# Layer 1 latent attention with the prompt's keys and values made per head, and three score banks

## The edit

The prompt's keys (`k_nT`) and values (`v_tok`) are made per head from the latent, in the block of the queries. The prompt's scores use `q_nT` with `k_nT` in place of `q_latT` with `cT`, and its results are written to `mergedT` at once. Three score banks and three probability buffers replace two. The samples keep the latent form, with `lat_s` and small products of their own. The block of the value product goes; the output weights load in the block of the memory attention, after its caches. The pages of sequence 2 are fetched in the samples' block, since their buffer is now in `heads_all`. Several tiles of the first block move into `heads_all` as well.

```diff
-        q_latT = sb("q_latent_T", [P, DN_H, 2, T], where=AT1)
+        heads_all = sb("heads_all", [P, DN_H * (T + SEQ) + NC_P * DN_H * P], where=AT1)
+        q_nT, k_nT, v_tok = ...   # views of heads_all: queries, keys, values by token
+        lat_s = sb("samples_latent", [P, DN_H, 2, NS], where=AT1)
...
@@ block of the queries, tensor, after the rope transposes of head h
-                        for a in range(2):
-                            n = 2 * h + a
...
-                            for t, at in HALVES:
-                                ins = TE.matmul(pp[n % 2][:, at], w_ukT[:, h, a * P:(a + 1) * P], q_nT[:, h, t], start=True, stop=True)
-                            ins.then_inc(s_l, 1)
+                        wait_after(pe, s_lk, h - 3)
+                        for a in range(2):
+                            ins = TE.matmul(key_banks[h % 4], w_uk[:, a, h * P:(h + 1) * P], cT[:, a, 0:SEQ], start=(a == 0), stop=(a == 1))
+                        ins.then_inc(s_l, 1)
+                    for c in range(NC_P):
+                        pe.wait_ge(s_lk, (4, DN_H, DN_H + 1, DN_H + 2)[c])
+                        for at in (slice(0, 512), slice(512, DN_H * P)):
+                            for a in range(2):
+                                ins = TE.matmul(pp[(c + 1) % 2][:, at], cT[:, a, c * P:(c + 1) * P], w_uv[:, a, at], start=(a == 0), stop=(a == 1))
+                        ins.then_inc(s_l, 1)
+                    pe.wait_ge(s_uk, DN_H)
+                    for h in range(DN_H):
+                        for a in range(2):
+                            n = 2 * h + a
+                            ins = TE.matmul(pp[2][:, n * NS:(n + 1) * NS], w_ukT[:, h, a * P:(a + 1) * P], q_nT[:, h, SEQ:T], start=True, stop=True)
+                    ins.then_inc(s_l, 1)
@@ prompt's attention
+            AHEAD = 3
+            pr = [sb(f"pr{k}", [P, SEQ], where=cx) for k in range(AHEAD)]
+            score_banks = [pp[0][:, 0:512], pp[0][:, 512:1024], pp[3][:, 0:512]]
...
-                    for b in range(CB):
+                    for b in range(2):
                         fetch_pages(pool, b)
...
-                        for a in range(2):
-                            TE.matmul(pp[0][:, o:o + k], q_latT[:, h, a, tq], cT[:, a, 0:k], start=(a == 0), stop=False)
-                        TE.matmul(pp[0][:, o:o + k], qrT[:, h, tq], krT[:, 0:k], start=False, stop=True).then_inc(s_s, 1)
+                        TE.matmul(q[:, 0:k], q_nT[:, h, tq], k_nT[:, h, 0:k], start=True, stop=False)
+                        TE.matmul(q[:, 0:k], qrT[:, h, tq], krT[:, 0:k], start=False, stop=True).then_inc(s_s, 1)
...
-                        for a in range(2):
-                            for k in range(i + 1):
-                                ins = TE.matmul(pp[2][:, o + a * P:o + (a + 1) * P], c_tok[:, k, a * P:(a + 1) * P], prT[n % 2][:, k, :], start=(k == 0), stop=(k == i))
+                        for k in range(i + 1):
+                            ins = TE.matmul(pp[2][:, o:o + P], v_tok[:, k, h * P:(h + 1) * P], prT[n % 2][:, k, :], start=(k == 0), stop=(k == i))
...
@@ order: TensorE scores(n + AHEAD), turn(n + 1), out(n); ScalarE, which had exp(n + 1) ahead of the copy of unit n:
-                        if n + 1 < len(units):
-                            exp(n + 1)
                         act.wait_ge(s_t, n + 1)
...
                         act.activation(prT[n % 2][:, 0:i + 1, :], pp[1][:, o:o + k].rearrange("p (k t) -> p k t", t=P), ACT.Copy).then_inc(s_e, 1)
+                        if n + 2 < len(units):
+                            exp(n + 2)
@@ VectorE: normalise(n + 1), maximum(n + AHEAD), keep(n - 1)
-                    V.tensor_copy(q_latT[:, h, :, i * P:(i + 1) * P], pp[2][:, o:o + 2 * P].rearrange("p (a t) -> p a t", a=2)).then_inc(s_k, 1)
+                        V.tensor_copy(mergedT[:, h, i * P:(i + 1) * P], pp[2][:, (n % 2) * 512:(n % 2) * 512 + P]).then_inc(s_k, 1)
@@ end of the samples' attention, tensor; VectorE copies the result to mergedT
+                    pe.wait_ge(s_ls, 2)
+                    for h in range(DN_H):
+                        for a in range(2):
+                            ins = TE.matmul(pp[1][:, h * NS:(h + 1) * NS], w_uv[:, a, h * P:(h + 1) * P], lat_s[:, h, a, :], start=(a == 0), stop=(a == 1))
+                    ins.then_inc(s_c, 1)
@@ the block of the value product goes
-                for h in range(DN_H):
...
-                            for a in range(2):
-                                ins = TE.matmul(pp[h % 4][:, at], w_uv[:, a, h * P:(h + 1) * P], q_latT[:, h, a, t], start=(a == 0), stop=(a == 1))
+        def out_weights1(sp):
+            for n in range(2):
+                load(sp, n, f"outb{n}", (slot3(n, 512), w_outb[:, :, n * 512:(n + 1) * 512]))
...
+            memory_attention(1, qmT1, mk1[:], mv1[:], kt1, [pr1[0][:], pr1[1][:]], prT1[:], zq1[:], st1, then_load=out_weights1)
```

More of the change, by code:

```diff
@@ L1412, in _, with memory_attention @@
                     TE.transpose(pp[n % 2][:, 512:512 + NS], rows_o[0:NS, NC_P, n * P:(n + 1) * P], ident[0:NS, 0:NS]).then_inc(s_t, 1)
-        def memory_attention(l, qmT, mkc, mvc, KT, pr, prT, Zq, stat, first=0):
+        def memory_attention(l, qmT, mkc, mvc, KT, pr, prT, Zq, stat, first=0, then_load=None):
             s_in = s_mem_in[l]
@@ L1428, in _ @@
                         load_mem_cache(sp, l, mkc, mvc)
+                    if then_load:
+                        then_load(sp)
                 @block.tensor
@@ L2284, in build @@
         AT1 = ctx.enter_context(ExitStack())
-        q_latT = sb("q_latent_T", [P, DN_H, 2, T], where=AT1)
+        heads_all = sb("heads_all", [P, DN_H * (T + SEQ) + NC_P * DN_H * P], where=AT1)
+        q_nT = heads_all[:, 0:DN_H * T].rearrange("p (h t) -> p h t", h=DN_H)
+        k_nT = heads_all[:, DN_H * T:DN_H * (T + SEQ)].rearrange("p (h t) -> p h t", h=DN_H)
+        v_tok = heads_all[:, DN_H * (T + SEQ):].rearrange("p (c n) -> p c n", c=NC_P)
+        lat_s = sb("samples_latent", [P, DN_H, 2, NS], where=AT1)
         qr_all = sb("q_rope_T", [P, DN_H * T], where=AT1)
@@ L2291, in build @@
         cqT = sb("cq_T", [P, 3, T], where=QX)
-        hT = q_latT[:].rearrange("p h a t -> p (h a t)")[:, 0:DJ * T].rearrange("p (j t) -> p j t", j=DJ)
+        hT = heads_all[:, 0:DJ * T].rearrange("p (j t) -> p j t", j=DJ)
         cos = const("cos").rearrange("p (c f) -> p c f", c=NCH)
@@ L2309, in build @@
             raw1 = sb("kv_raw", [P, NCH, W_KV], where=cx)
-            rawq = sb("cq_raw", [P, NCH, QL], where=cx)
+            rawq = heads_all[:, DJ * T + 3 * D:DJ * T + 3 * D + NCH * QL].rearrange("p (c n) -> p c n", c=NCH)
             sqr = sb("sq1", [P, QL], where=cx)
@@ L2318, in build @@
             pgf = sb("pages_f", [P, DB], where=cx)
[L2319 to L2322, removed]
+            xn_at = [heads_all[:, DJ * T + k * D:DJ * T + (k + 1) * D] for k in range(3)]
+            comb = Combine("combine0", [qr_all[:, k * D:(k + 1) * D] for k in range(3)] + [xn_at[2]])
+            xn = xn_at[0:2]
             n_scaled, n_turned, n_kept = (sem(f"norm1_{m}") for m in ("scaled", "turned", "kept"))
@@ L2471, in _ @@
                     d(V.tensor_tensor(c_tok[:], c_tok[:], bc(g_lat[:], 1, NCH), ALU.mult))
-                    d(V.tensor_tensor(rawq[:], rawq[:], bc(st[:, 1, :], 2, QL), ALU.mult))
+                    d(V.tensor_tensor(rawq, rawq, bc(st[:, 1, :], 2, QL), ALU.mult))
                     rotate(d, kr_tok[:], raw1[:, :, KL:], tmp[:], lambda t: t)
@@ L2489, in build @@
             w_uk = ring[1][:, 0:1536].rearrange("p (a n) -> p a n", a=2)
-            q_nT = sb("q_nope_T", [P, DN_H, T], where=cx)
             qr_raw = ring[1][:, 1536:3456].rearrange("p (c h n) -> p c h n", c=NCH, h=DN_H)
@@ L2493, in build @@
             tmq = sb("qr_tmp", [P, NCH, DN_H, RP // 2], where=cx)
+            key_banks = [pp[k][:, o:o + 512] for k in range(2) for o in (0, 512)]
             s_w, s_n, s_nk, s_r, s_rk, s_d, s_u, s_uk, s_l, s_lk, s_t, s_tk = (
@@ L2534, in _ @@
                         TE.transpose(pp[3][0:RP, SEQ:T], qr_tok[0:NS, NC_P, h, :], ident[0:NS, 0:NS]).then_inc(s_t, 1)
+                        if h == 0:
+                            pe.wait_ge(s_nk, DN_H)
+                        wait_after(pe, s_lk, h - 3)
[10 more added lines that the diff above has]
+                    for h in range(DN_H):
                         for a in range(2):
                             n = 2 * h + a
[L2537 to L2542, removed]
-                            for t, at in HALVES:
-                                ins = TE.matmul(pp[n % 2][:, at], w_ukT[:, h, a * P:(a + 1) * P], q_nT[:, h, t], start=True, stop=True)
-                            ins.then_inc(s_l, 1)
+                            ins = TE.matmul(pp[2][:, n * NS:(n + 1) * NS], w_ukT[:, h, a * P:(a + 1) * P], q_nT[:, h, SEQ:T], start=True, stop=True)
+                    ins.then_inc(s_l, 1)
                 @block.scalar
@@ L2552, in _ @@
```

(122 more changed lines are left out.)

## What the kernel has to compute

```python
q_nope, q_rope = q[..., :QK_NOPE], q[..., QK_NOPE:]
q_rope = apply_rope(q_rope, cos[:, None], sin[:, None])
q_lat = jnp.einsum('blhn,chn->blhc', q_nope, w_uk)
s = einsum('bqhc,bkc->bhqk', q_lat, c) + einsum('bqhr,bkr->bhqk', q_rope, kr)   # * MLA_SCALE
# prompt: causal softmax over its 512 tokens; samples: softmax over 2,048 paged tokens and their own 4
out_lat = einsum('bqhk,bkc->bqhc', p, c)
o = jnp.einsum('blhc,chv->blhv', out_lat, w_uv).reshape(B, L, H * V_HEAD)
mo = memory_attention(qm, mem_k, mem_v)
return jnp.concatenate([o, mo], axis=-1) @ w_out
```

## Baseline

| what | value |
|---|---|
| median of 3 runs | 1743.87 us (1740.88 to 1750.09) |
| profiled execution, span | 1739.1 us (the times list no time of its own for it) |
| TensorE matmul busy | 1475.6 us, 85% of the span |
| VectorE busy | 617.6 us, 36% |
| ScalarE busy | 384.5 us, 22% |
| DMA | 328.99 MB, mean 189 GB/s |
| block with the queries, from the trace | 1038.4 to 1083.5 us |
| prompt's attention | 1084.5 to 1173.5 us |
| samples' attention | 1174.2 to 1282.6 us |
| value product | 1283.6 to 1296.4 us |
| memory attention | 1297.3 to 1339.1 us |

### Profiler output for the unedited kernel

How to read it: one execution, slowest core, us unless ns; L and a number is a source line. 1 busy time by engine, 2 the same in 40 slices (tenths; PEclk the granted TensorE clock), 3 DMA queues, 4 the chain that set the end, 5 groups by cost and what they waited for, 6 DMA issues and landing times. The chain is left out here.

```text
span 1739.1 us, 23072 instructions
## 1 busy us (share of the span) xinstructions
PE 1475.6 (85%) x9105; PEld 1003.8 (58%) x9105; DVE 617.6 (36%) x1410; ACT 384.5 (22%) x996; POOL 226.5 (13%) x227
## 2 busy tenths in 40 slices
PE   6999869899988886998886799999977977998880
PEld 3788756799966445554442566666655454554440
DVE  3455412456356114132111643445523141231114
ACT  2244203344422110111011212223413010111111
POOL 0000011111141001222221100001100001222213
PEclk9999969899976997999897899999988987999995
DMA  9611270000054527899995510403432466999984
GB/s 315 181 73 73 72 154 0 1 1 2 9 194 147 218 78 274 329 384 384 396 400 205 190 62 5 177 1 122 182 142 102 168 239 229 378 393 401 397 314 175
DMA packets 106935, 328.99 MB, mean 189 GB/s; under 512 B 19189, under 2 KB 59997, under 8 KB 81951
## 3 DMA queue, kind: packets, MB, share of 16 engines
q1 hardware_dynamic: 90546, 275.43, 43.1%
q0 software_dynamic: 15040, 47.74, 7.7%
q10 hardware_dynamic: 1248, 4.46, 0.6%
HBM read 301.46 MB, written 41.84 MB: 197 GB/s over the span
## 5 line engine op out<-in xcount | busy, mean ns | idle before, releaser
L1948 PE MATMUL pp<-ring,uT 128*64 128x256 f32 x1728 | 231.0, 410 | 35.6 <-issue 25.3
L1948 PEld LDWEIGHTS pp<-ring,uT 128*64 128x64 f32 x1728 | 124.4, 141 | 132.7 <-issue 65.9
L559 PE MATMUL pp<-uT,ring 128*128 128x272 f32 x576 | 135.2, 393 | 0.9 <-PEq L359 0.9
L559 PEld LDWEIGHTS pp<-uT,ring 128*128 128x128 f32 x576 | 108.0, 190 | 22.2 <-issue 1.0
L1630 PE MATMUL pp<-ring,uT 128*128 128x512 f32 x256 | 113.5, 606 | 4.2 <-PEq L135 4.2
L1969 PE MATMUL pp<-ring,uT 128*64 128x512 f32 x432 | 103.2, 598 | 1.2 <-ACT uT L1999 1.2
L1993 ACT ACTIVATE uT<-pp 128x128 f32<-128x128 f32 x64 | 17.7, 277 | 380.0 <-PE pp L1948 380.0
L1987 DVE COPY uT<-pp 128x128 f32<-128x128 f32 x64 | 18.6, 291 | 233.0 <-PE pp L1958 233.0
L2124 POOL DMA_INDIRECT expert_rows<-uT,row_of_slot x64 | 64.7, 1011 | 246.0 <-ACT uT L1999 242.2
L1630 PEld LDWEIGHTS pp<-ring,uT 128*128 128x128 f32 x256 | 49.7, 195 | 66.8 <-issue 66.8
L1936 PE MATMUL pp<-consts 64*128 64x64 f32 x512 | 70.3, 281 | 18.3 <-DMA consts<-normed_rows,token_of_slot 18.3
(11 more groups left out here) (603 smaller groups left out, 2483.7 us busy)
## 6 DMA issues: line engine op xcount, KB each, us to landing
ring<-in_w_exp_gate SPq DMA_DIRECT2D x54, 1024.0 KB, 21.3
ring<-in_w_exp_up SPq DMA_DIRECT2D x54, 1024.0 KB, 27.7
ring<-in_w_exp_down SPq DMA_DIRECT2D x54, 1024.0 KB, 27.7
ring<-in_w_in_a SPq DMA_DIRECT2D x4, 3072.0 KB, 11.4
scaled_rows<-in_w_exp_gate SPq DMA_DIRECT2D x10, 1024.0 KB, 25.4
scaled_rows<-in_w_exp_up SPq DMA_DIRECT2D x10, 1024.0 KB, 29.6
expert_rows<-zero_rows SPq DMA_DIRECT2D x4, 2048.0 KB
scaled_rows<-in_w_exp_down SPq DMA_DIRECT2D x10, 512.0 KB, 22.2
```

What stands on the lines that cost most here:

```text
L559: TE.matmul(pp[n % 2][:, at], w[:, j, ct * P:(ct + 1) * P], uT[:, j, t], start=(j == 0), stop=(j == DJ - 1))
L1948: ins = TE.matmul(pp[0][q * SLOTS:(q + 1) * SLOTS, b * 512:b * 512 + 2 * P], xT[b][:, j, :], w[:, :, j, q, :], start=(j == 0), stop=(j == ...
```

## Measured

New time over old: 0.9896, so faster.

The kernel takes 1725.53 us (median of 4 runs, 1724.43 to 1727.24) against 1742.46 us before in the same comparison: a ratio of 0.9896, 95% interval 0.9879 to 0.9914, about 17 us less. The profiled execution has a span of 1723.8 us against 1739.1 us.

A forecast was written before the change was run, and what follows sets the result against it. TensorE was taken to set the time where the change acts. The queries' stage at +13, attention at -25 and tail at -9 sum to -21 us: 1,723 us predicted, range 1,710 to 1,736.

The forecast's parts named there:

- the attention: Prompt's attention: scores lose one of two latent products, result product halves, VectorE waits lengthen; 25 us off.
- Keys and values in the block of the queries: Queries' stage: latent projection (12.6 us) goes; keys (11.3), values (11.6) and samples' narrow products come; about 13 us growth.
- the values: Queries' stage: values add four times a 512 and a 256 pair, 1.88 + 1.03 us, so 11.6 us.
- the twelve narrow products: Queries' stage: narrow products for the samples add some 2.5 to 5 us, estimated from 16 in 6.62 us.
- 28 us of products: Prompt's attention, TensorE: scores lose 14 us for six heads; result product halves, 30.6 to about 15 us.
- the wait behind the 512-wide unit: Prompt's attention: TensorE waits longer for VectorE, about 1.2 instead of 0.6 us per head.
- The value product: Tail: value stage of 12.79 us plus about 1 us change-over goes, 4 to 5 us return for samples; gives 9 us.
- The output weights behind the memory caches: Tail: these weights load after the memory caches, still ahead of their use; no time added in the sum.
- the later page fetch: Tail: third page fetch, moved later, has two sequences' work to hide behind; no time added in the sum.
- The way to the other side: Attention: TensorE waits more often, loses its clock; remaining 55 us take 110, kernel about 1,772 us; 5 in 100.

## Review

### Why the prediction was right

The main cause is the halving of TensorE's work in the prompt's attention. With keys and values per head, a score needs one product beside the rope product instead of two, and a result one of 128 columns instead of two. TensorE's busy time in that block fell from 83.05 to 62.24 us, and the block from 89.75 to 69.09 us. With only two score banks and the per-head products a head took 10.37 us instead of 14.08; with three banks and the old latent products 13.97 us, and the block even 93.46 us. So the products gave the time, and the banks did not.

The forecast was 1,723 us in a range of 1,710 to 1,736; 1725.53 us was measured, 17 us less than before where 21 were forecast. The mechanism was as forecast. One term was mis-sized, the attention, which gave 20.66 us instead of 25, and in two terms errors cancelled by luck. Point by point:

- Keys and values in the block of the queries were to cost about 13 us. They cost 12.09: the step of a head, latent projection before and keys after, went from 2.6 to 2.5 us, the values took 10.32 us from start to start against 11.6 forecast, and the twelve narrow products 2.76 us, the low end of 2.5 to 5.
- The attention was to lose 25 us: 28 us of products less 3 us for VectorE's longer waits. At full clock it came to that, (14.08 - 9.89) x 6 = 25.1 us, but by luck. The products gave 26.3 us (a head without its wait went from 13.48 to 9.09 us), and the wait behind the 512-wide unit cost 1.2 us (0.60 to 0.80 us per head, not 1.2). With two banks that wait is 1.19 us; the third bank, which the forecast gave no price, made it 0.80.
- The block lost only 20.66 us all the same. The step that was mis-sized is the attention's start and end, which were to run as in the kernel before: the forecast weighed a loss of the clock for the whole attention alone. TensorE ran at half clock for 13.7 us at the start, before for 3.4, and for 3.4 us at the end, before not at all. Half of its busy time in these stretches was lost: 6.1 and 1.7 us, before 1.7. These 6.1 us more, less 1.6 us by which the rest of the start and the end got shorter, are the difference between 25.1 and 20.66 us.
- The value product was to give 9 us net. It gave 9.37, by luck again: 13.76 us of the block went, and 4.39 came back in the samples' attention. Its end grew by 5.9 us, with new products of 32 columns that took 5.33 us at half clock; but the clock fell later, and the last sequence's products ahead of that took 1.93 instead of 3.47 us.
- The output weights behind the memory caches, and the later page fetch, were to cost nothing. The memory attention took 43.66 us as before. Its first score products took 3.92 us at half clock instead of 2.07, and the wait behind them shrank from 6.21 to 4.36 us, so this cost nothing either.
- The way to the other side was a TensorE that waits more often and loses its clock for the whole attention. It lost it at the start and at the end alone. In the steady part the clock was 1.00 with a wait of 0.80 us in every head. (The 1,772 us given for that case do not follow from its terms: 110 in place of 90 us, 13 more and 9 less make 1,768 us.)

What brings the clock down at the start is settled in part. In the kernel after it fell 2.5 us into the block, ahead of TensorE's first wait there, the 1.57 us for VectorE's first normalised probabilities; in the kernel before it fell behind such a wait, of 1.43 us. Moving the samples' twelve narrow products away from the end of the block ahead changed nothing (attention 69.01 us). Taking the wait of 1.57 us away left 10.2 us at half clock (65.32 us). Both parts of the change lengthen the stretch: with three banks and the old products it was 10.2 us, with two banks and the new ones 6.8. With the rope products spread over all 128 rows, at the same columns, it was gone in the one profiled execution, and the kernel took 1717.62 us. So the form of the rope products has a part in it, with the same pause at the block's start and the same first wait. That run also shortened the products, so whether their rows or their shorter times kept the clock up stays open. Why the clock falls at the attention's end as well, and does not with two banks or with the first wait taken away, is open too.

The Trainium skill, "TensorE: Matmul & The Clock Gate", section "What's actually happening", says that the slow clock is the default and that activity releases it. The trace agrees in that the clock came back while TensorE worked; but from 1105 to 1110 us it was busy for 5.00 of 5.00 us in the records, at 0.50.

The third bank shortens a head by 0.48 us, 2.9 us in all, and the longer time at half clock takes that back: the attention was 68.43 us with two banks and 69.09 with three.

### What to carry to other kernels

Where TensorE sets the pace, count its columns per unit of work and subtract: here that gave 28 us for the steady part's products, and 26.3 were measured. Then look at the first ten microseconds of the stage and at its last ones by themselves, with the granted clock of short stretches: here the clock took 6.1 us more there than before, and the longest wait in them was 1.57 us. A deeper pipeline is worth its steady gain less what its start and end cost, and here nothing was left of it. Products over 64 of the 128 rows between products over 128 can be dearer than their columns say: zero rows that make them full took another 8 us off this kernel.

### What the runs showed of the hardware that was not expected

- A product over 64 rows among products over 128 costs more than its columns. Two records of 512 columns took 1.06 us from start to start, and the full-height product ahead of it 0.95 us; with all products over 128 rows both took 0.86 us. The Trainium skill, "TensorEngine Tiling (Array Packing)", section "Key Properties", says that a change of the tiling mode drains the engine; the trace fits that, with 0.09 us more for the product ahead of the 64-row one and 0.20 us more for the 64-row one itself, but no run here shows that a 64-row product counts as such a change.
- TensorE can stay at half clock while its records leave no gap: of the 13.7 us at the attention's start the last 9.7 us, behind its one wait of 1.57 us, were busy throughout at 0.50. The same kernel had 13.7 us again in a second profile.
